# Whole 2048-column weight pieces split by one rounding and one subtraction, in rings of five loaded pieces and three high parts

## What was changed

A w piece is now rounded by one instruction over 2048 columns and subtracted by one. The low part is written over the loaded piece: `raw` and `w_lo` are the same five slots of a whole piece, and `w_hi` has three slots of a whole piece. A slot that held a w piece is loaded again when TensorE is done with that piece (`piece_done`), one that held an m piece when VectorE has read it (`mod_read`). The loads stay in the order of the stream. No phase is looped any more: the code of every chunk is written out.

```diff
 PIECE = KPP * COLS
 SUB = PIECE // 2
-RAW_SLOTS = 4
-SPLIT_SLOTS = 4
+RAW_SLOTS = 5
+HI_SLOTS = 3
...
 def is_looped(name, chunks):
-    return len(chunks) >= 6 and name != "kv"
+    return False
...
-        raw = sb("raw", [P, RAW_SLOTS, PIECE])
-        w_hi = sb("w_hi", [P, SPLIT_SLOTS, SUB], F32R)
-        w_lo = sb("w_lo", [P, SPLIT_SLOTS, SUB], F32R)
+        with nc.sbuf_tensor("raw", [P, RAW_SLOTS, PIECE], F32) as raw:
+            pass
+        w_lo = sb("w_lo", [P, RAW_SLOTS, PIECE], F32R)
+        w_hi = sb("w_hi", [P, HI_SLOTS, PIECE], F32R)
...
-            with sp.Fori(1, full) as i:
-                for s in range(RAW_SLOTS):
-                    sp.wait_ge(stream, i * (2 * RAW_SLOTS) + (2 * (s + 1) - 2 * RAW_SLOTS))
-                    sp.dma_start(raw[:, s, :], io["stream"][bass.ds(i * (RAW_SLOTS * P) + s * P, P), :]) \
-                        .then_inc(raw_loaded[s], 16)
...
+            for g in range(RAW_SLOTS, n_pieces):
+                if kinds[g - RAW_SLOTS][0] == "w":
+                    w_pieces += 1
+                    sp.wait_ge(piece_done, w_pieces)
+                else:
+                    m_pieces += 1
+                    sp.wait_ge(mod_read, m_pieces)
                 sp.dma_start(raw[:, g % RAW_SLOTS, :], io["stream"][g * P:(g + 1) * P, :]) \
                     .then_inc(raw_loaded[g % RAW_SLOTS], 16)
...
             def split_hi(cur, u, tok):
-                act.wait_ge(raw_loaded[slot], cur.val(lambda c: 16 * ((c.n["G"] + off) // RAW_SLOTS + 1)))
-                if cur.second is not None or chunk.n["S"] + u >= SPLIT_SLOTS:
-                    act.wait_ge(sub_done, cur.val(lambda c: c.n["S"] + u - SPLIT_SLOTS + 1))
-                n = KT * NGATE if chunk.kind == "gate" else SUB
-                half = (u % 2) * SUB
-                act.activation(w_hi[:, out, 0:n], raw[:, slot, half:half + n], ACT.Copy).then_inc(hi_ready, 1)
+                g, w = chunk.n["G"] + off, chunk.n["W"] + u // 2
+                act.wait_ge(raw_loaded[g % RAW_SLOTS], 16 * (g // RAW_SLOTS + 1))
+                if w >= HI_SLOTS:
+                    act.wait_ge(piece_done, w - HI_SLOTS + 1)
+                n = KT * NGATE if chunk.kind == "gate" else PIECE
+                act.activation(w_hi[:, w % HI_SLOTS, 0:n], raw[:, g % RAW_SLOTS, 0:n], ACT.Copy).then_inc(hi_ready, 1)
...
             def split_lo(cur, u, tok):
-                dve.wait_ge(hi_ready, cur.val(lambda c: c.n["S"] + u + 1))
-                dve.tensor_tensor(w_lo[:, out, 0:n], raw[:, slot, half:half + n], w_hi[:, out, 0:n].bitcast(F32),
-                                  ALU.subtract).then_inc(stream, 2 if chunk.kind == "gate" else 1)
+                dve.wait_ge(hi_ready, w + 1)
+                n = KT * NGATE if chunk.kind == "gate" else PIECE
+                dve.tensor_tensor(w_lo[:, g % RAW_SLOTS, 0:n], raw[:, g % RAW_SLOTS, 0:n],
+                                  w_hi[:, w % HI_SLOTS, 0:n].bitcast(F32), ALU.subtract).then_inc(lo_ready, 1)
...
                     if t == "s":
-                        split_lo(cur, u, tok)
+                        if u % 2 == 0:
+                            split_lo(cur, u, tok)
                         u += 1
...
-                    pe.wait_ge(stream, cur.val(lambda c: 2 * (c.n["G"] + off) + u % 2 + 1))
+                    if u % 2 == 0:
+                        pe.wait_ge(lo_ready, w + 1)
...
-                    last.then_inc(sub_done, 1)
+                    if u % 2 or kind == "gate":
+                        last.then_inc(piece_done, 1)
                     u += 1
```

More of the change, by code:

```diff
@@ L159, in plan @@
             add(f"dn{layer}{part}", ["dn"], 4, dn_pat, ("down", layer, part))
-    count = dict(c=0, G=0, S=0, M=0, zlo=0, zsum=0, tap2=0, tap1=0, conv=0, gated=0, prod=0, ahi=0, alo=0, xup=0,
+    count = dict(c=0, G=0, W=0, S=0, M=0, zlo=0, zsum=0, tap2=0, tap1=0, conv=0, gated=0, prod=0, ahi=0, alo=0, xup=0,
                  vread=0, moved=0)
@@ L185, in plan @@
             count["S"] += ch.nsub
+            count["W"] += ch.kinds_of.count("w")
             k = ch.kind
@@ L293, in build @@
         mod_sums = sb("mod_sums", [P, len(MODS) * KT])
-        mod_col = sb("mod_col", [P, 4])
         small = sb("small", [P, N_SMALL])
@@ L333, in build @@
         hi_ready = sem("hi_ready")
-        stream = sem("stream")
-        sub_done = sem("sub_done")
+        lo_ready = sem("lo_ready")
+        mod_read = sem("mod_read")
+        piece_done = sem("piece_done")
         tile_done = sem("tile_done")
@@ L348, in build @@
         ident_set = sem("ident_set")
-        mod_moved = sem("mod_moved")
         mod_ready = sem("mod_ready")
@@ L477, in done_wait @@
         def done_wait(eng, prev):
-            eng.wait_ge(sub_done, prev.val(lambda c: c.n["S"] + c.nsub))
+            eng.wait_ge(piece_done, prev.val(lambda c: c.n["W"] + c.kinds_of.count("w")))
         UPDATES = {0: [(0, j) for j in range(TPC)], 1: [(1, j) for j in range(TPC)],
@@ L842, in _ @@
             sp.dma_start(x[:, :, :], io["x"].rearrange("p (k t) -> p k t", t=T)).then_inc(x_loaded, 16)
-            first_pieces((2, 3))
+            first_pieces((2, 3, 4))
             sp.dma_start(small[:, :], io["small"]).then_inc(small_loaded, 16)
-            full = n_pieces // RAW_SLOTS
-            with sp.Fori(1, full) as i:
-                for s in range(RAW_SLOTS):
-                    sp.wait_ge(stream, i * (2 * RAW_SLOTS) + (2 * (s + 1) - 2 * RAW_SLOTS))
-                    sp.dma_start(raw[:, s, :], io["stream"][bass.ds(i * (RAW_SLOTS * P) + s * P, P), :]) \
-                        .then_inc(raw_loaded[s], 16)
-            for g in range(full * RAW_SLOTS, n_pieces):
-                sp.wait_ge(stream, 2 * (g - RAW_SLOTS + 1))
+            kinds = [(kind, ch) for ch in EVERY for kind in ch.kinds_of]
+            w_pieces = m_pieces = 0
+            for g in range(RAW_SLOTS, n_pieces):
[5 more added lines that the diff above has]
+                    sp.wait_ge(mod_read, m_pieces)
                 sp.dma_start(raw[:, g % RAW_SLOTS, :], io["stream"][g * P:(g + 1) * P, :]) \
@@ L874, in split_hi @@
                 off, chunk = cur.first.piece_of[tok], cur.first
-                slot = cur.static(lambda c: (c.n["G"] + off) % RAW_SLOTS)
-                out = cur.static(lambda c: (c.n["S"] + u) % SPLIT_SLOTS)
-                act.wait_ge(raw_loaded[slot], cur.val(lambda c: 16 * ((c.n["G"] + off) // RAW_SLOTS + 1)))
-                if cur.second is not None or chunk.n["S"] + u >= SPLIT_SLOTS:
-                    act.wait_ge(sub_done, cur.val(lambda c: c.n["S"] + u - SPLIT_SLOTS + 1))
-                n = KT * NGATE if chunk.kind == "gate" else SUB
-                half = (u % 2) * SUB
-                act.activation(w_hi[:, out, 0:n], raw[:, slot, half:half + n], ACT.Copy).then_inc(hi_ready, 1)
+                g, w = chunk.n["G"] + off, chunk.n["W"] + u // 2
[4 more added lines that the diff above has]
+                act.activation(w_hi[:, w % HI_SLOTS, 0:n], raw[:, g % RAW_SLOTS, 0:n], ACT.Copy).then_inc(hi_ready, 1)
             def make_h(name, tiles, fresh, ready):
@@ L1000, in step @@
                     if t == "s":
-                        split_hi(cur, u, tok)
+                        if u % 2 == 0:
+                            split_hi(cur, u, tok)
                         u += 1
@@ L1037, in mod_piece @@
+                dve.wait_ge(hi_ready, w + 1)
+                n = KT * NGATE if chunk.kind == "gate" else PIECE
+                dve.tensor_tensor(w_lo[:, g % RAW_SLOTS, 0:n], raw[:, g % RAW_SLOTS, 0:n],
+                                  w_hi[:, w % HI_SLOTS, 0:n].bitcast(F32), ALU.subtract).then_inc(lo_ready, 1)
             def mod_piece(cur, m, tok):
-                off = cur.first.piece_of[tok]
-                slot = cur.static(lambda c: (c.n["G"] + off) % RAW_SLOTS)
-                dve.wait_ge(raw_loaded[slot], cur.val(lambda c: 16 * ((c.n["G"] + off) // RAW_SLOTS + 1)))
@@ L1042, in mod_piece @@
-                looped = cur.first.in_looped
+                g = cur.first.n["G"] + cur.first.piece_of[tok]
+                dve.wait_ge(raw_loaded[g % RAW_SLOTS], 16 * (g // RAW_SLOTS + 1))
                 slice_, kt = mod_place(cur.first.n["M"] + m)
                 column = KT * slice_ + kt
-                out = mod_col[:, m:m + 1] if looped else mod_sums[:, column:column + 1]
-                if looped and m == 0:
-                    dve.wait_ge(mod_moved, cur.val(lambda c: c.n["moved"]))
+                piece = raw[:, g % RAW_SLOTS, :]
@@ L1049, in mod_piece @@
                 dve.wait_ge(c_ready, 1)
[L1050 to L1059, removed]
+                dve.tensor_tensor_reduce(piece, piece, c_all[:, :], 1.0, 0.0, ALU.mult, ALU.add,
+                                         mod_sums[:, column:column + 1]).then_inc(mod_read, 1)
@@ L1061, in mod_vector @@
             def mod_vector(k, quarter=None):
                 if quarter is None:
-                    dve.wait_ge(stream, 2 * (MOD_END[k]["piece"] + 1))
```

(24 more changed lines are left out.)

## What the kernel has to compute

```python
def conv_ffn(h, w_up, conv_w, conv_b, w_down):
    z = h @ w_up                                   # 2048 x 11264
    zp = jnp.pad(z, ((0, 0), (CONV_W - 1, 0), (0, 0)))
    z = conv_b + sum(conv_w[k] * zp[:, k:k + T] for k in range(CONV_W))
    a, v = jnp.split(z, 2, axis=-1)
    return (jax.nn.silu(a) * v) @ w_down

def chunked_sgu(h, w_in, v_gain, w_s, b_s, w_out):
    u, v = jnp.split(jax.nn.gelu(h @ w_in), 2, axis=-1)
    ...
    return (u * sv.reshape(B, T, SGU_WIDTH)) @ w_out

def adaln(c, w, b, n):
    m = jax.nn.silu(c) @ w + b                     # one row against a 2048 x 12288 matrix
    return jnp.split(m[:, None, :], n, axis=-1)
```

## Baseline

| | |
|---|---|
| median of 3 timed runs | 2696.38 us (2695.71 to 2696.85) |
| span of the profiled execution | 2699.8 us |
| TensorE matmul busy | 2556.0 us, 95% |
| VectorE (DVE) busy | 2120.2 us, 79% |
| ScalarE (ACT) busy | 1237.2 us, 46% |
| chain that ended last, by engine | PE 74%, DVE 12%, DMA 6%, issue 3%, ACT 3%, POOL 2% |
| load of one piece, issue to landing, median of all 645 | 5.5 us |

### Its profile

How to read it: one execution, slowest core, us unless ns; L and a number is a source line. 1 busy time by engine, 2 the same in 40 slices (tenths; PEclk the granted TensorE clock), 3 DMA queues, 4 the chain that set the end, 5 groups by cost and what they waited for, 6 DMA issues and landing times.

```text
span 2699.8 us, 38453 instructions
## 1 busy us (share of the span) xinstructions
PE 2556.0 (95%) x13984; PEld 2192.4 (81%) x13984; DVE 2120.2 (79%) x2557; ACT 1237.2 (46%) x1638; POOL 454.1 (17%) x229
## 2 busy tenths in 40 slices
PE   3789999998999999999998999999899999999998
PEld 2568888887888888888887889788788888888887
DVE  6967898899888878887789896687987756665665
ACT  2254443444544345534544444483454535453543
POOL 4000110233112011200132400172212101110110
PEclk9899999999999999999999998898999999999999
DMA  7979688886777876787665877406677654555443
GB/s 291 386 305 351 243 324 326 324 325 233 280 267 280 331 263 260 268 316 287 257 237 225 323 279 295 182 2 234 246 280 270 239 193 176 190 193 184 178 178 133
DMA packets 94310, 685.47 MB, mean 254 GB/s; under 512 B 10465, under 2 KB 10465, under 8 KB 11233
## 3 DMA queue, kind: packets, MB, share of 16 engines
q1 hardware_dynamic: 93746, 681.27, 66.7%
q10 hardware_dynamic: 432, 2.38, 0.2%
HBM read 681.51 MB, written 2.10 MB: 253 GB/s over the span
## 4 chain that ended last, share of the span: by engine, by line
PE 74%; DVE 12%; DMA 6%; issue 3%; ACT 3%; POOL 2%; ACTq 0%; DVEq 0%; SPq 0%; POOLq 0%
PE banks L1393 42%; PE banks L1395 21%; DMA raw<-in_stream 6%; DVE w_lo L1034 4%; DVE raw L1050 3%; PE banks L1362 2%; PE banks L1364 2%; PE banks L1365 2%; ACT w_hi L883 1%; PE banks L755 1%; DVE zpad L1130 1%; DVE temp L1098 1%; DVE temp L1140 1%; PE banks L719 1%; PE banks L741 1%
## 5 line engine op out<-in xcount | busy, mean ns | idle before, releaser
L1393 PE MATMUL banks<-h_op,w_hi 128*128 128x512 f32 x3840 | 1373.4, 402 | 42.6 <-DVE w_lo L1034 23.2
L1034 DVE TENSOR_TENSOR w_lo<-raw,w_hi 128x1024 fp32r<-128x1024 f32 x841 | 1072.8, 1300 | 425.4 <-ACT w_hi L883 421.6
L883 ACT ACTIVATE w_hi<-raw 128x1024 fp32r<-128x1024 f32 x841 | 870.5, 1054 | 982.1 <-PE banks L1395 580.8
L1395 PE MATMUL banks<-h_op,w_lo 128*128 128x256 f32 x3840 | 1085.7, 283 | 0.0
L1393 PEld LDWEIGHTS banks<-h_op,w_hi 128*128 128x128 f32 x3840 | 730.8, 190 | 227.1 <-DVE w_lo L1034 27.1
L1393 PE MATMUL banks<-act_op,w_hi 128*128 128x512 f32 x2176 | 772.6, 399 | 11.6 <-POOL act_op L1258 6.8
L1395 PEld LDWEIGHTS banks<-h_op,w_lo 128*128 128x128 f32 x3840 | 735.2, 191 | 0.1
L1395 PE MATMUL banks<-act_op,w_lo 128*128 128x256 f32 x2176 | 613.0, 282 | 0.0
L1050 DVE CUSTOM_DVE_ANT_0 raw<-raw,c_all 128x2048 f32<-128x2048 f32 x224 | 559.1, 2517 | 13.1 <-ACT c_all L869 9.6
L1393 PEld LDWEIGHTS banks<-act_op,w_hi 128*128 128x128 f32 x2176 | 411.4, 189 | 113.9 <-issue 8.4
L1395 PEld LDWEIGHTS banks<-act_op,w_lo 128*128 128x128 f32 x2176 | 414.0, 190 | 0.0
(11 more groups left out here) (149 smaller groups left out, 1392.8 us busy)
## 6 DMA issues: line engine op xcount, KB each, us to landing
raw<-in_stream SPq DMA_DIRECT2D x645, 1024.0 KB, 5.5
x_res<-in_x SPq DMA_DIRECT2D x1, 2048.0 KB, 11.2
out_x<-x_res SPq DMA_DIRECT2D x4, 512.0 KB, 5.1
mix_area<-in_w_s ACTq DMA_DIRECT2D x1, 1024.0 KB, 4.9
mix_area<-in_b_s ACTq DMA_DIRECT2D x1, 1024.0 KB, 8.2
small<-in_small SPq DMA_DIRECT2D x1, 682.0 KB, 16.2
attn_area<-in_pos ACTq DMA_DIRECT2D x1, 273.0 KB, 5.5
c_all<-in_c SPq DMA_DIRECT2D x1, 8.0 KB
```

The costliest lines, as they stand in the source:

```text
L883: act.activation(w_hi[:, out, 0:n], raw[:, slot, half:half + n], ACT.Copy).then_inc(hi_ready, 1)
L1034: dve.tensor_tensor(w_lo[:, out, 0:n], raw[:, slot, half:half + n], w_hi[:, out, 0:n].bitcast(F32), ALU.subtract).then_inc(stream, 2 if ch ...
L1393: pe.matmul(banks[:, g + j, :], hi[:, k, P * j:P * (j + 1)], operand[:, kt, :], start=(kt == 0), stop=False, skip_group_check=True)
L1395: last = pe.matmul(banks[:, g + j, 0:T], lo[:, k, P * j:P * (j + 1)], operand[:, kt, 0:T], start=False, stop=(kt == last_kt), skip_group_c ...
```

## A guess before measuring

The prediction took TensorE to bound the kernel where the change acts. From 2696 us it took off 20 for regained waits and added 122 for P3 and F3 stalls and 15 for the head: 2813 us, range 2745 to 2885.

## On the chip

New time over old: 1.109, so slower.

The changed kernel takes 2992.82 us (2990.47 to 2995.54), against 2696.61 us before on the same chip: a ratio of 1.109, 95% interval 1.107 to 1.112. It is 10.9% slower, on the side that was forecast, but the loss is 296 us where 117 were expected. The profiled execution took 2992.31 us (span 2990.6).

What follows compares the result with a forecast made beforehand.

Steps and rivals of the forecast that it cites:

- In the P3 order the next chunk's first piece must be loaded, rounded and subtracted while TensorE works through one piece, and stands 3.3 us: P3 and F3 chunks: 8.9 us of load, rounding and subtracting against 5.6 us; 37 x 3.3 = 122 us.
- A stall costs its idle time and nothing more: Behind P3 and F3 chunks: each stall counted only as 3.3 us of idle TensorE, 122 us in all.
- P2 (w w w m w m) leaves 11 us or more and should not stall: P2 chunks: the order leaves 11 us or more, so no stall was expected and nothing added.
- The larger instructions save time off the path, and 20 us of waits are regained: VectorE and ScalarE: some tenths of a us saved a piece, mostly off the path; 20 of 60 us waits regained.
- 15 us for the head, where TensorE waits 32 us for low parts before: Head: loads also wait for TensorE, adding 15 us; 32.0 us of the waits for low parts lay there before.
- P0, which has no m pieces, should not stall: P0 chunks: 11 us or more are left, so no stall was expected.
- The strongest counter-case: Whole run: loads take 2.4 us, stalls shrink to about 1 us a chunk, 60 us of waits vanish: about 2675 us; faster 0.09.

## Looking back

### Why the prediction was right in direction and wrong in size

The main cause of the 296 us: in the P3 order (w w w m m w m) the load of a chunk's first weight piece now starts only when TensorE has finished the third piece of the chunk before, and a piece that is split whole reaches TensorE only after that load, a rounding of 1.9 us and a subtraction of 2.3 us in a row. TensorE, which had next to no idle time there before, stands 3.5 to 3.8 us and then runs slowly. With the split put back into halves alone, and every other part of the change kept, the kernel took 2789.8 us: 203 of the 296 us. With the P3 order alone changed (w w m w m w m), so that this load starts two pieces ahead, it took 2833.7 us; with both, 2718.1 us. The two gains overlap (203 + 159 is more than 275), since either takes most of the same wait away.

- *In the P3 order the next chunk's first piece must be loaded, rounded and subtracted while TensorE works through one piece, and stands 3.3 us.* Right, and well sized: load 4.73, rounding 1.92, subtraction 2.30, against 5.65 us, waits of 3.5 to 3.8 us. The timeline has 36 waits behind such chunks, 128 us in all (one is of 1.3 us), where 37 of 3.3 us, 122 us, were predicted. Between the third piece's end and the next chunk's first matmul nothing else stands in the chain.
- *A stall costs its idle time and nothing more.* This step failed, by omission: the sum of 2813 us had no term for the clock. Behind these waits the pairs of matmuls took 0.64 us instead of 0.35, mostly for some 3 us and at times for 6; the same 13,984 matmuls were busy 80.6 us longer and the mean granted clock fell from 0.973 to 0.937. In twelve P3 chunks where TensorE was busy 271 us before at a clock of 1.00, it was busy 292 us at 0.93. When 14 other matmuls ran in place of the wait, the clock there was 0.98, and the whole kernel got 31 us faster with more work to do. The Trainium skill, "TensorE: Matmul & The Clock Gate", section "HAM oscillation — how this bites in real kernels", describes a kernel that pays for its waits for loads a second time in a slowed clock, at every turn of its loop; this trace agrees, with 0.64 against 0.35 us a pair.
- *P2 (w w w m w m) leaves 11 us or more and should not stall.* Wrong, and for a reason outside the load. The four phases with P2 lost 55 us (737 to 792), the wait of their first chunk behind P3 included. But ScalarE, not a load, holds the rest: it works in order and stands 7 us for GpSimd in the evacuation (the step that takes the finished chunk before out of TensorE's banks) before it may round the fourth piece. Before, half a piece then was enough for TensorE to go on, and it waited about 2 us; now a whole piece has to be rounded and subtracted, and it waits 4.2 us, with the clock at its lower level behind it. Over the run the waits for a fourth piece were 59 us instead of 30. With halves back these phases took their old time (733 us).
- *The larger instructions save time off the path, and 20 us of waits are regained.* The saving was there (80 us on VectorE, 66 on ScalarE), but it did not show in the time: waits for low parts rose from 60 to 231 us. The prediction weighed the instructions by their busy time; what counted was the time until the first half could be used, 4.2 us instead of 2.3.
- *15 us for the head, where TensorE waits 32 us for low parts before.* It lost 29 (175.8 to 204.4 us), 25 of them in longer waits for low parts. (Of the 32 us before, 29 were in the head; the row that was read also counts two later phases.) Each w piece there follows two m pieces, and its load waits behind one that needs TensorE. Halves brought 13 of them back.
- *P0, which has no m pieces, should not stall.* Right: the last five phases took 570 us against 568. There four pieces of nothing but weights are ahead, and both a late load and a whole split are hidden.

Of the span's growth of 291 us, the prediction had 117 (122 behind P3, 15 in the head, 20 taken off). The 174 us that it lacked are 81 of slow clock, 29 in waits for the fourth piece, 20 that were to be regained and were not, 10 more of waits in the head, 5 more behind P3 (1 us of those waits was there before), and 29 of other waits, for operands and in the attention, that were not followed.

The strongest counter-case, loads at the best rate of 2.4 us, did not come: a load took 4.73 us from the event that freed its slot to its landing, close to the 4.5 us that were estimated. That the loads start late in the ring was not the whole of the matter either, as the 203 us show that came back with halves alone. With the low parts beside the loaded pieces again, so that a slot was free as soon as it had been subtracted, but with pieces split whole into two high slots in place of three, the kernel still took 2962.3 us. Two high slots of whole pieces left nothing in hand, and even the phases without m pieces, which the change itself had not slowed, lost 36 us.

### What to carry to other kernels

Add up the latency from the event that frees a buffer to the first instruction that can use its next content, and set it against what the consumer still has in hand at that place of the order; one larger instruction is cheaper in busy time and later in its first result. Count buffers in the unit that is handed on: four slots of halves let the consumer go on where two slots of whole pieces in the same memory did not. For a TensorE that never waits, price a wait of 3.5 us with the slow stretch behind it, about half as much again here: in twelve chunks 43 us of such waits came with 20 us of added busy time.

### What the runs showed of the hardware that was not expected

- Not every wait lowers the clock, and the length of a wait alone does not tell which will. In the same twelve chunks, twelve waits of 3.5 to 3.8 us each had a stretch at a granted clock of 0.50 behind them (0.93 over all), while sixteen of up to 1.7 us, with the split in halves, left it at 1.00. In between it went either way: in the kernel before, a wait of 2.26 us that ended at 866.0 us left the clock at 1.00, and one of 1.86 us that ended at 1003.8 us had a stretch at 0.50 behind it (length, TensorE busy, granted clock, DMA share, GB/s):

```profile
866.20:869.20 3.00, 3.00 (x18) 1.00 0.51 161
1005.50:1008.50 3.00, 3.00 (x11) 0.50 0.80 270
```

- A load of 1 MB that was issued into an idle queue took 4.73 us until its data could be used, while loads in a row moved 401 to 442 GB/s from 546 to 553 us, 2.4 to 2.6 us for the same bytes. The Trainium skill, "DMA: Bandwidth & Descriptors", section "Bandwidth", lists 6.15 us of transfer for 1 MB, measured on loads that GpSimd issues; here SyncE issues them, and the measured 4.73 us decides.
